# Retention by pairs of heads, and head norm sums and spreads in row and column groups of TensorE

## What was changed

Retention handles two heads at a time. The scores of both are issued together, from partitions 0 to 63 and 64 to 127, into two banks; one VectorE instruction applies the decay to both, one copy and one square take both outputs. All eight sums of squares are made at one place (T 43): head h goes to the 32 PSUM partitions of column group h % 4. The roots then lie on 128 partitions, and the spreads of heads 0 to 3 (T 46) and 4 to 7 (T 49) each read from one row group of 32. The second four wait until the first four have been multiplied in. The decay tile, which held two heads that were loaded separately, is now loaded for two at once. The attention's sums and spreads use the same groups, at the places where they were.

```diff
-ROOT_AT = 45
-SPREAD_AT = 47
-RET_FULL = {48: (0, 1), 49: (2, 3), 50: (4, 5), 51: (6, 7)}
-RET_HI = {49: (0, 1), 50: (2, 3), 51: (4,)}
+RET_SUM_AT = 43
+ROOT_AT = 44
+SPREAD_AT = (46, 49)
+RET_FULL = {47: (0, 1), 48: (2, 3), 50: (4, 5), 51: (6, 7)}
+RET_HI = {48: (0, 1), 49: (2, 3), 51: (4,)}
+HEAD_BATCHES = HEADS // TILES     # TILES = 4, TILE = P // TILES = 32
...
+        def tile_of(h):
+            return slice(TILE * (h % TILES), TILE * (h % TILES + 1))
+        def tile_sums(h):
+            return const("head_sums")[:, TILE * (h // TILES):TILE * (h // TILES + 1)]
+        def tile_rows(h):
+            return head_rows[tile_of(h), P * (h // TILES):P * (h // TILES + 1)]
...
-            def decay_load(h):
-                if h >= 2:
-                    sp.wait_ge(S["rw_done"], h - 1)
-                sp.dma_start(decay[:, (h % 2) * DEC_W:(h % 2 + 1) * DEC_W], t["decay"][:, h * DEC_W:(h + 1) * DEC_W])...
+            def decay_load(p):
+                if p:
+                    sp.wait_ge(S["rw_done"], p)
+                sp.dma_start(decay[:, :], t["decay"][:, 2 * p * DEC_W:2 * (p + 1) * DEC_W])...
...
 # ScalarE
-                h = T - RET_AT - 2
-                if 0 <= h < HEADS: ... Square of one head into one of two buffers
+                for p in range(HEAD_PAIRS):
+                    if T == RET_AT + 2 * p + 2:
+                        x = slice(2 * p * SEQ, 2 * (p + 1) * SEQ)
+                        act.wait_ge(S["ro_full"], p + 1)
+                        nc.scalar.activation(ret_sq[:, x], yr[:, x], ACT.Square).then_inc(S["ro_sq"], 1)
...
 # VectorE (before: the same per head, copy at T = RET_AT + 1 + h, decay at T = RET_AT + h)
+                for p in range(HEAD_PAIRS):
+                    if T == RET_AT + 2 * p + 1:
+                        dve.wait_ge(S["ro_done"], p + 1)
+                        v.tensor_copy(yr[:, 2 * p * SEQ:2 * (p + 1) * SEQ], bank(6 + p % 2)).then_inc(S["ro_full"], 1)
+                    if T == RET_AT + 2 * p:
+                        dve.wait_ge(S["rs_done"], p + 1)
+                        dve.wait_ge(S["in_dec"], 16 * (p + 1))
+                        if p >= 2:
+                            dve.wait_ge(S["ro_done"], p - 1)
+                        v.scalar_tensor_tensor(out=wk3(p % 2), in0=two(4), scalar=0.125, in1=decay[:, :].rearrange("p (a n) -> p a n", a=2), ...)
...
 # TensorE, attention
-                ins = pe.matmul(bank(2 if h < EARLY_HEADS else 4, SEQ, SEQ, parts=slice(0, HEADS)), const("head_sums")[:, HEADS * h:HEADS * (h + 1)],
-                                qk[:, h * QKW:h * QKW + SEQ], start=(h == first), stop=(h == last))
+                ins = pe.matmul(bank(2 if h < EARLY_HEADS else 4, SEQ, SEQ, parts=tile_of(h)), tile_sums(h), qk[:, h * QKW:h * QKW + SEQ],
+                                start=(h < TILES or h >= EARLY_HEADS), stop=(h + TILES > last))
...
 # TensorE, retention
+                for p in range(HEAD_PAIRS):
+                    if T == RET_AT + 2 * p + 1:
...
+                        pe.wait_ge(S["rw_done"], p + 1)
+                        if p >= 2:
+                            pe.wait_ge(S["ro_full"], p - 1)
+                        for j in range(2):
+                            h, w = 2 * p + j, wk3(p % 2)[:, j]
+                            pe.matmul(bank(6 + p % 2, SEQ, j * SEQ), rvt[:, h * P:(h + 1) * P], w[:, 0:SEQ], start=True, stop=False)
+                            ins = pe.matmul(bank(6 + p % 2, P, j * SEQ + P), rvt[:, D + h * P:D + (h + 1) * P], w[:, SEQ:DEC_W], start=False, stop=True)
+                        ins.then_inc(S["ro_done"], 1)
+                    if T == RET_AT + 2 * p:
...
+                        for j in range(2):
+                            ins = pair_scores(4 + j, rk, rq, j, p)
+                        ins.then_inc(S["rs_done"], 1)
+                if T == RET_SUM_AT:
+                    pe.wait_ge(S["ro_sq"], HEAD_PAIRS)
+                    for h in range(HEADS):
+                        ins = pe.matmul(bank(6, SEQ, parts=tile_of(h)), tile_sums(h), ret_sq[:, h * SEQ:(h + 1) * SEQ], start=(h < TILES), stop=(h >= TILES))
+                    ins.then_inc(S["ro_ss"], 1)
+                for b in range(HEAD_BATCHES):
+                    if T == SPREAD_AT[b]:
+                        if b == 0:
+                            pe.wait_ge(S["ro_rstd"], 1)
+                        else:
+                            pe.wait_ge(S["mix_full"], b * TILES)
+                        for h in range(b * TILES, (b + 1) * TILES):
+                            pe.matmul(bank(4 + h % TILES, SEQ), tile_rows(h), rstd[tile_of(h), 0:SEQ], start=True, stop=True).then_inc(S["ro_spread"], 1)
```

More of the change, by code:

```diff
@@ L79 @@
 V_SPLIT_AT = {3: (1, 0), 4: (1, 1), 7: (2, 0), 8: (2, 1), 14: (3, 0), 15: (3, 1)}
+TILES = 4
+TILE = P // TILES
 EARLY_HEADS = 6
@@ L90 @@
 RG_AT = 44
-ROOT_AT = 45
-SPREAD_AT = 47
-RET_FULL = {48: (0, 1), 49: (2, 3), 50: (4, 5), 51: (6, 7)}
-RET_HI = {49: (0, 1), 50: (2, 3), 51: (4,)}
+RET_SUM_AT = 43
[4 more added lines that the diff above has]
+HEAD_BATCHES = HEADS // TILES
+HEAD_PAIRS = HEADS // 2
 RET_BESIDE = 5
@@ L107 @@
 for _name, _n in (("ident", P), ("ones", P), ("row_sums", 2 * ROW_BATCH), ("quad_sums", ROW_TILES * ROW_BATCH), ("one_row", 44), ("first", 4), ("blk64", P), ("rot16", P), ("rot32", P), ("after", P),
-                  ("half_sums", 2 * HEADS * HEADS), ("head_sums", HEADS * HEADS), ("keep", DEC_W), ("cosA", SEQ), ("sinA", SEQ), ("cosB", SEQ), ("sinB", SEQ)):
+                  ("half_sums", 2 * HEADS * HEADS), ("head_sums", HEAD_BATCHES * TILE), ("keep", DEC_W), ("cosA", SEQ), ("sinA", SEQ), ("cosB", SEQ), ("sinB", SEQ)):
     CONST[_name] = (_at, _n)
@@ L154, in make_constants @@
     halves = np.zeros((P, HEADS, 2 * HEADS))
-    heads = np.zeros((P, HEADS, HEADS))
+    heads = np.zeros((P, HEAD_BATCHES, TILE))
     for h in range(HEADS):
         halves[i, h, 2 * h + i // 64] = 1.0
-        heads[:, h, h] = 1.0
     put("half_sums", halves.reshape(P, -1))
+    for b in range(HEAD_BATCHES):
+        heads[:, b, b] = 1.0
     put("head_sums", heads.reshape(P, -1))
@@ L186, in make_constants @@
     dft = np.concatenate([x.reshape(2, P, -1).transpose(1, 0, 2).reshape(P, -1) for x in (dft_d, dft_n)], 1)
-    sel = np.zeros((HEADS, HEADS, P))
-    for e in range(HEADS):
-        sel[e, e] = 1.0
+    sel = np.zeros((TILES, TILE, HEAD_BATCHES, P))
+    for b in range(HEAD_BATCHES):
+        sel[:, b, b] = 1.0
     iota = np.concatenate([np.arange(SLOTS - HALF), np.arange(SLOTS - P, SLOTS - HALF)])
@@ L196, in make_constants @@
         "half_rows": np.ascontiguousarray(halves.transpose(2, 1, 0).reshape(2 * HEADS, HEADS * P), np.float32),
-        "head_rows": np.ascontiguousarray(sel.reshape(HEADS, HEADS * P), np.float32),
+        "head_rows": np.ascontiguousarray(sel.reshape(P, HEAD_BATCHES * P), np.float32),
         "slot_rows": np.ascontiguousarray(np.tile(rows, (P, 1)), np.float32),
@@ L287, in build @@
         zcol = sb("zcol", KD)
-        head_rows = sb("head_rows", HEADS * P, parts=HEADS)
+        head_rows = sb("head_rows", HEAD_BATCHES * P)
         epsc = sb("epsc", 1)
@@ L379, in build @@
         yr = sb("yr", HEADS * SEQ, at=region)
+        ret_sq = sb("ret_sq", HEADS * SEQ, at=sq_at)
         A = At(region)
@@ L629, in value_bank, with late_tiles @@
             return 2 if h < EARLY_HEADS else 4 + h - EARLY_HEADS
+        def tile_of(h):
[4 more added lines that the diff above has]
+            return head_rows[tile_of(h), P * (h // TILES):P * (h // TILES + 1)]
+        def late_tiles(i):
+            return slice(TILE * (EARLY_HEADS % TILES) if i else 0, P)
         def unit_cols(x, n):
@@ L704, in stage_sem @@
             return S[name]
-        for name in ("in_lam", "v_done", "qk_summed", "in_dft", "in_dec0", "in_dec1", "in_router", "router_scaled",
+        for name in ("in_lam", "v_done", "qk_summed", "in_dft", "in_dec", "in_router", "router_scaled",
                      "qk_sq", "qk_rot", "qk_roped", "qk_ss", "qk_var", "qk_rstd", "qk_done", "s_done", "max_done", "exp_done",
@@ L899, in _ @@
                 plain(name, w, c0)
-            def decay_load(h):
-                if h >= 2:
-                    sp.wait_ge(S["rw_done"], h - 1)
-                sp.dma_start(decay[:, (h % 2) * DEC_W:(h % 2 + 1) * DEC_W], t["decay"][:, h * DEC_W:(h + 1) * DEC_W]).then_inc(S[f"in_dec{h % 2}"], 16)
+            def decay_load(p):
+                if p:
+                    sp.wait_ge(S["rw_done"], p)
+                sp.dma_start(decay[:, :], t["decay"][:, 2 * p * DEC_W:2 * (p + 1) * DEC_W]).then_inc(S["in_dec"], 16)
             def decays(name):
@@ L909, in after @@
                     h = beside_at(name) + c - DECAY_AT
-                    if 2 <= h < HEADS:
-                        decay_load(h)
+                    if 2 <= h < HEADS and h % 2 == 0:
+                        decay_load(h // 2)
                 return after
             sp.wait_ge(evacuated, 4 * ph["sbq"][0])
```

(46 more changed lines are left out.)

## The program it belongs to

```python
# retention_chunkwise, written by the kernel as one masked product per head
scores = einsum('bhncd,bhnmd->bhncm', qc, kc) * decay      # 256 x 256, lower block triangle
y_ret  = einsum('bhncm,bhnme->bhnce', scores, vc)          # plus the carried state, in the same decay
y_ret  = y_ret * rsqrt(mean(y_ret * y_ret, axis=-1) + EPS) # per head and token, over 128
y_ret  = (silu(r_g) * from_heads(y_ret) * ret_norm_g) @ w_ret_out
# differential attention, per head
o = rms_norm(o, sub_g) * (1 - lambda_init);  out = o @ w_o
```

## The kernel as it stood

| what | before |
|---|---|
| median of 3 runs | 1948.81 us (1947.13 to 1949.18) |
| profiled execution, its own time | 1944.2 us |
| profiled execution, span | 1942.1 us |
| TensorE busy | 1873.1 us, 96% of the span |
| VectorE busy | 1359.6 us, 70% |
| ScalarE busy | 946.8 us, 49% |
| mean granted TensorE clock | 0.98 of full speed |
| share of TensorE in the chain that ended last | 86% |
| retention, from its first scores to the first retout matmuls | about 1447 to 1515 us of the span |

### Its profile

The page is one execution under the profiler, slowest core; times in us unless marked ns, Lnnn a source line. Parts: engine busy times, 40 slices in busy tenths (PEclk is TensorE's granted clock), DMA queues, the critical chain, the costliest instruction groups (busy, mean ns, idle before and its releaser), DMA issues.

```text
span 1942.1 us, 31601 instructions
## 1 busy us (share of the span) xinstructions
PE 1873.1 (96%) x12127; PEld 1617.9 (83%) x12127; DVE 1359.6 (70%) x1984; ACT 946.8 (49%) x1481; POOL 0.2 (0%) x4
## 2 busy tenths in 40 slices
PE   5999999999999899999999999999999979999997
PEld 3777777776767799999999999999997967777786
DVE  5789999985766676667666666676765753337797
ACT  3325765653325454455445454455545443335685
POOL 0000000000000000000000000000000000000000
PEclk7999999999989999999999999999999979999999
DMA  9857997985311166666665466665545445779895
GB/s 326 236 175 233 301 280 228 289 262 157 103 43 44 49 184 180 197 176 185 180 200 168 127 172 179 188 178 160 160 134 158 138 141 208 287 274 331 310 348 201
DMA packets 516380, 383.08 MB, mean 197 GB/s; under 512 B 13825, under 2 KB 473994, under 8 KB 516130
## 3 DMA queue, kind: packets, MB, share of 16 engines
q1 hardware_dynamic: 515744, 381.12, 63.3%
q10 hardware_dynamic: 514, 0.30, 0.1%
HBM read 380.32 MB, written 1.05 MB: 196 GB/s over the span
## 4 chain that ended last, share of the span: by engine, by line
PE 86%; DVE 5%; ACT 3%; DMA 2%; SPq 1%; issue 1%; DVEq 0%; ACTq 0%
PE ps L2439 17%; PE ps L2441 17%; PE ps L2440 17%; PE ps L3121 3%; PE ps L3123 3%; PE ps L3122 3%; PE ps L2452 2%; PE ps L2453 2%; PE ps L2454 2%; PE ps L3151 2%; PE ps L3149 2%; PE ps L3150 2%; PE ps L3137 1%; DVE lo L1510 1%; ACT hi L991 1%
## 5 line engine op out<-in xcount | busy, mean ns | idle before, releaser
L2439 PE MATMUL ps<-nhi,hi 128*128 128x258 f32 (+2 forms) x1920 | 590.1, 307 | 0.3 <-DVE lo L1510 0.3
L2441 PE MATMUL ps<-nhi,lo 128*128 128x258 f32 (+2 forms) x1920 | 587.6, 306 | 0.0
L2440 PE MATMUL ps<-nlo,hi 128*128 128x258 f32 (+2 forms) x1920 | 585.7, 305 | 0.0
L1510 DVE TENSOR_TENSOR lo<-raw,hi 128x1024 fp32r<-128x1024 f32 (+2 forms) x388 | 460.6, 1189 | 115.1 <-ACT hi L991 114.7
L991 ACT ACTIVATE hi<-raw 128x1024 fp32r<-128x1024 f32 (+2 forms) x388 | 395.4, 1024 | 247.8 <-PE ps L2441 190.3
L2439 PEld LDWEIGHTS ps<-nhi,hi 128*128 128x128 f32 x1920 | 364.1, 190 | 34.7 <-issue 16.2
L2441 PEld LDWEIGHTS ps<-nhi,lo 128*128 128x128 f32 x1920 | 363.4, 189 | 16.8
L2440 PEld LDWEIGHTS ps<-nlo,hi 128*128 128x128 f32 x1920 | 363.3, 189 | 16.1
L2439 PE MATMUL ps<-hhi,hi 128*128 128x256 f32 (+1 forms) x576 | 177.2, 308 | 0.0
L2440 PE MATMUL ps<-hlo,hi 128*128 128x256 f32 (+1 forms) x576 | 176.5, 306 | 0.0
L2441 PE MATMUL ps<-hhi,lo 128*128 128x256 f32 (+1 forms) x576 | 176.5, 306 | 0.0
(11 more groups left out here) (428 smaller groups left out, 3030.1 us busy)
## 6 DMA issues: line engine op xcount, KB each, us to landing
raw<-in_ffn_w_gu SPq DMA_DIRECT2D x176, 512.0 KB, 4.7
modw<-in_w_mod SPq DMA_DIRECT2D x56, 1024.0 KB, 7.5
raw<-in_ffn_w_d SPq DMA_DIRECT2D x64, 512.0 KB, 4.4
raw<-in_w_in SPq DMA_DIRECT2D x36, 512.0 KB, 4.0
raw<-in_w_exp_gate SPq DMA_DIRECT2D x36, 512.0 KB, 5.7
raw_more<-in_w_exp_up SPq DMA_DIRECT2D x36, 512.0 KB, 5.2
mod_early<-in_w_mod SPq DMA_DIRECT2D x16, 1024.0 KB, 10.1
raw<-in_w_exp_down SPq DMA_DIRECT2D x32, 512.0 KB, 6.9
```

The costliest lines, as they stand in the source:

```text
L1510: v.tensor_tensor(lo[:, s], raw[:, s], hi[:, s].bitcast(F32), ALU.subtract).then_inc(lo_ready, 1)
L2439: pe.matmul(bank(u, T), w_hi(u, k), h_, start=(k == 0), stop=False)
L2440: pe.matmul(bank(u, T), w_hi(u, k), l_, start=False, stop=False)
L2441: ins = pe.matmul(bank(u, T), w_lo(u, k), h_, start=False, stop=(k == nk - 1))
```

## On the chip

Change in run time: -0.43%.

| | before | after |
|---|---|---|
| median, 9 executions each | 1945.94 us (1942.43 to 1949.18) | 1937.35 us (1935.82 to 1940.54) |
| ratio after / before | | 0.9957, 95% interval 0.9946 to 0.9969 |
| profiled execution, its own time | 1944.2 us | 1939.2 us |
| its span | 1942.1 us | 1937.4 us |

The change makes the kernel faster by 0.43%, that is 8.4 us (6.0 to 10.5). The median of before is that of nine executions here; the first three had 1948.81. The forecast of 6.3 us less lies inside the interval, but the forecast time of 1942.5 us, set against 1948.81, lies 5 us too high, and the lower end of its range, 1938.5 us, lies 1.2 us above the measured median.

A forecast was written before the change was run, and what follows sets the result against it. The prediction took TensorE to bound the retention stretch where the change acts. It summed 10.7 us of removed work + 0.5 us in the attention - 4.9 us of waits to 6.3 us saved, giving 1942.5 us, from 1938.5 to 1947.5.

The forecast's parts named there:

- The forecast of 6.3 us less: Whole kernel: 10.7 us of TensorE work removed plus 0.5 in the attention, less 4.9 of new waits.
- TensorE bounds the stretch: Retention: weight matmuls stand back to back with small fp32 matmuls between them, so whatever those cost lies on the path.
- scores, sums and spreads should fall from 6.8, 4.2 and 5.0 us to 3.4, 1.1 and 1.3: Retention: groups run at once; spreads in two visits instead of four; fewer visits save some 0.5 us more.
- the way to the other side: Groups of 32 partitions don't overlap, each decay pair comes 2 to 3 us late; time 1952 us; slower: 0.07.
- Waits come back for 4.9 us: Retention: 1.7 us for the decay product, 1.8 for later pairs, squares and decay loads, 1.4 before the second spreads.
- The attention gains 0.5 us because VectorE holds its norm: Attention's norm, sums and spreads in groups: a gain of only some 0.5 us, as VectorE holds that norm.
- 10.7 less 4.9: Retention: about 10.7 us of TensorE work lost, of which 4.9 us return as waits.
- The time, 1942.5 us, from 1938.5 to 1947.5: Whole kernel's forecast time and range; faster by over 0.2%: 0.72, within 0.2%: 0.21, slower: 0.07.

The follow-up runs named there:

- the six traces: Profiled executions: one each of the kernel before, retention part alone, attention part alone, and serial sums and spreads; two of the whole change.

## Review

### Why the prediction was right in its main mechanism and wrong in its time

The main cause of the 8.4 us (6.0 to 10.5) is that the head norm's sums and spreads in the retention, small fp32 matmuls that stood one after the other on TensorE's full path, now run at once in different column and row groups. With these put back into one group, and the pairs of heads and their overlapping scores kept, the kernel took as long as before (ratio 0.9998, 0.9984 to 1.0012). With the retention's part alone it kept most of the gain (0.9966, 0.9952 to 0.9981), and with the attention's part alone nothing clear of noise (0.9995, 0.9983 to 1.0007). So what the pairs saved by overlapping scores and fewer visits was about used up by the waits that pairs and batches brought and by the fall of the clock behind one of them. Groups for sums and spreads without pairs were not tried.

Point by point:

- *TensorE bounds the stretch, and scores, sums and spreads should fall from 6.8, 4.2 and 5.0 us to 3.4, 1.1 and 1.3; right.* Scores take 0.86 us for two heads, so 3.4 for eight; sums 1.00; spreads 0.64 and 0.65. The prediction argued this from two row groups of 64 and named as the way to the other side that groups of 32 might not overlap. For column groups the trace of before had an answer that it did not use: in the rows below, eight fp32 matmuls of another part of the program, in four column groups of 32, take 0.97 us (440.84 to 441.81). For four row groups the prediction had no row, and the step held. Eight sums one after the other took 3.55 us, in four column groups 1.00, 3.6 times less; four spreads 1.92 and 0.64, 3.0 times. The Trainium skill, page "TensorE: Matmul & The Clock Gate", section "Part 3: Packing small matmuls — row/col tiling", gives 3.07 times for four row groups of 32 with 512 columns; the traces agree for the spreads, 3.0 times with 256 columns of fp32.

```profile
440.84 1.05 PE L2523 MATMUL ps<-modw,csil_rows 128*32 128x256 f32 x16
441.81 0.61 PE L2559 MATMUL ps<-cst,mrow 128*128 128x8 f32 x4
```

- *Waits come back for 4.9 us; right as a sum and nearly so by place.* The decay product of two heads made TensorE wait 2.76 us at slab 37 where it waited 1.33, and 1.21 at a later pair; the squares cost 0.30; the second spreads waited 1.45 us for the four heads before them, where 1.4 was forecast. Together the waits grew by 4.5 us.
- *The attention gains 0.5 us because VectorE holds its norm; the reason right, the term not borne out.* The six sums became 1.7 us shorter, the wait for the roots 1.35 us longer and the later waits for low parts 0.7 us longer. What was missed is what can come behind such a wait: TensorE's clock was granted at 1.2 GHz, the values took 2.99 us for 1.92, and the stretch came out 1.1 us longer in both traces of the whole change. In the one trace with the attention's change where the clock did not fall there, it was 0.3 us shorter.
- *Not in the sum: the same in the retention.* In all three traces that have the retention's groups, the clock falls behind the wait of 2.76 us. The stretch to the next scores takes 4.5 us, and 2.91 in the one kernel with the same wait where it did not fall: 1.6 us given back. So the retention's stretch shrank by 5.2 us where the forecast had 10.7 less 4.9, that is 5.8.
- *The time, 1942.5 us, from 1938.5 to 1947.5; wrong.* The step that failed is the starting point. 6.3 us were taken from 1948.81, the median of three executions that lay within 2 us of each other. Executions of the kernel before spread from 1939 to 1950 us, and their median is 1945.94 over nine and 1945.13 over twenty-nine. Of the 5.2 us between forecast and measured time 2.9 come from that; from 1945.94 the same gain and width would have given 1939.6, from 1935.6 to 1944.6, which holds the measured 1937.35. The other 2.3 are the gain itself, 8.6 us between the two medians where 6.3 was forecast, and this difference is no larger than the measurement's own uncertainty.

That the forecast gain of 6.3 us lies in the interval does not show its terms right. In the two traces of the whole change the retention is 5.2 and 5.1 us shorter, but the attention's norm is 1.1 us longer, and the part behind the retention 1.1 to 1.6 us longer, with a third fall of the clock at the first matmuls of retout: 2.5 to 2.9 us less together, where the medians show 7.4 and 8.4. Without the three falls these stretches would be some 4 us shorter; that is an estimate from the same stretches where the clock did not fall (1.6, 1.4 and 1.1 to 1.6 us), and it would make some 7 us less than before.

The profiled executions of the whole change took longer than its medians, 1939.2 and 1943.2 us against 1937.35 of nine and 1937.77 of seven, while that of before was 1.7 us faster than its median. And the times go with the mean granted clock. The 29 executions of before reach from 1949.90 us at the lowest clock, 0.978, to 1939.06 at the highest, 0.986. The two profiled executions of the whole change stand at 0.979 and 0.978, the others behind its medians at 0.979 to 0.982. This fits fewer falls in the others, but where the clock fell in them is not on record, so it stays open. The time until the attention's last softmax multiplication also differed by 5 us among the six traces, though the change does not act before it.

### What to carry to other kernels

Where TensorE has no idle time, look for small matmuls that use a part of its rows or columns and stand back to back: put them on different row or column groups and issue them together, and four took little more than one here (spreads: 0.64 us, where two had taken 1.06). Then count what must come together for it: a pair needs both its products, and a batch all its squares or roots, so of 10.7 us of work 4.5 came back as waits on the engines that feed TensorE. Weigh each step by itself: the pairs alone, with the sums and spreads serial, gained nothing. Where TensorE was waiting already, as at the attention's norm, a faster matmul mostly lengthens the wait. And take the starting point from as many executions as there are: three that agree may all lie on one side.

### What the runs showed of the hardware

The granted clock fell to half, 1.2 GHz, behind waits of TensorE that the kernel before did not have, and not each time: behind the wait of 2.76 us in three of four traces and in the fourth behind one of 1.44, and behind that of 1.71 us in the attention in three of four. Behind the wait of 1.76 us before retout, which the kernel before has too, it fell in both traces of the whole change and in no other. It stayed at half for 3 to 4 us at these places, and for about 7 behind the wait of 1.44. A fall cost 1.6 us in the retention and up to 1.4 in the attention's norm, against traces where it did not come, so a new wait of TensorE can cost half as much again as its length or more.

Small fp32 matmuls of 256 columns overlapped in four column groups of 32 (eight in 1.00 us, 3.55 one after the other) and in four row groups of 32 (four in 0.64 us, 1.92 one after the other).
